# Hybrid RG-LRU / mLSTM layer: PSUM banks, VectorE's order and GpSimd's share changed in the first two tiles

### What is the reference?

```python
u = rmsnorm(x, pre_mix_gain)
p = u @ w_in                    # 1024 -> rg_x, rg_gate, q, k, v, o (512 each), i, f (4 each)
# channel group: conv over 4 tokens, two block-diagonal gates, linear recurrence
xc = conv4(rg_x);  r, i = sigmoid(xc @ Wr + br), sigmoid(xc @ Wi + bi)
a = exp(-8 * r * softplus(-lam));  h = scan(a, sqrt(1 - a*a) * i * xc)     # h_t = a_t h_{t-1} + b_t
y_rg = rmsnorm(h * gelu(rg_gate))
# 4 heads: k, q = silu(conv4(.)), log_f = log_sigmoid(f + bf), log_i = i + bi
# state C = sum over tokens of exp(decay + log_i - max) * k v^T, with a running max as stabiliser
y_ml = headnorm(sigmoid(o) * mlstm(q, k, v, log_i, log_f))
x = x + rmsnorm(concat(y_rg, y_ml) @ w_out)
x = x + rmsnorm(relu(rmsnorm(x) @ w_up) ** 2 @ w_down)
```

### Which lines change?

`first tile`: the second v job moves from bank unit[2] to the bank of `st_ps`, and waits for `rstd_copied`. VectorE evicts the second x job right behind the first and computes the gate values after it. The low part of the gate weights and the log1p series of the forget gates go from VectorE to GpSimd, with VectorE's reciprocal ahead of the series. `second tile`: the second and third job use unit[2] and `ri_ps[1]`, the spread of the inverse norms uses `ri_ps[0]`; the v jobs stand one before and one after the second pair of recurrence gates; the first job of the third tile runs ahead of the spread of that tile's norms; and the orders on ScalarE and VectorE are written out anew. From the third tile on the order is as before.

```diff
...
         kt_ps, st_ps, sm = ps[:, 5, :], ps[:, 6, :], ps[:, 7, :]
-        bc_ps = st_ps[:, 0:TS]
-        other_bank = {3: kt_ps, JOBS + 1: ri_ps[0], JOBS + 2: ri_ps[1]}
+        other_bank = {3: kt_ps, V_JOB + 1: st_ps, JOBS + 1: unit[2], JOBS + 2: ri_ps[1]}
+        def bc_ps(t):
+            return (ri_ps[0] if t == 1 else st_ps)[:, 0:TS]
         gate_ps = sm[:, 272:304].rearrange("p (c n) -> p c n", c=NCH)
...
+                def first_forget_gates():
+                    pool.wait_ge(sem("z_inverse"), 2)
+                    log1p(*(z[:, gate_cols] for z in (log_z, log_s, log_t, log_o)))
+                    link(nc.gpsimd.tensor_scalar(lf[:], gs[:, :, NG:], 0.0, None, ALU.min))
+                    link(nc.gpsimd.tensor_tensor(lf[:], lf[:], log_o[:, gate_cols].rearrange("p (c h) -> p c h", c=NCH), ALU.subtract))
+                    nc.gpsimd.tensor_scalar(lf[:], lf[:], valid[:, 0, 0:1], None, ALU.mult).then_inc(sem("lf_made"), 1)
                 decay_rates()
...
                 nc.gpsimd.tensor_copy(gate_hi[:], gate_raw[:]).then_inc(sem("gate_w_split"), 1)
+                pool.wait_ge(sem("gate_w_split"), 1)
+                nc.gpsimd.tensor_tensor(gate_lo[:], gate_raw[:], gate_hi[:].bitcast(F32), ALU.subtract).then_inc(sem("gate_w_split"), 1)
+                pool.wait_ge(sem("valid_in"), 32)
                 for t in range(NT):
                     high_of_xc(t, 0)
+                    if t == 0:
+                        first_forget_gates()
                     high_of_xc(t, 1)
...
                 def bank_of(n):
-                    if n in (JOBS + 1, JOBS + 2):
-                        pe.wait_ge(sem("ri_taken"), n - JOBS + 2)
+                    if n == V_JOB + 1:
+                        pe.wait_ge(sem("rstd_copied"), 1)
+                    elif n == JOBS + 1:
+                        pe.wait_ge(sem("proj_taken"), 3)
+                    elif n == JOBS + 2:
+                        pe.wait_ge(sem("ri_taken"), NG)
                     elif n > 3:
...
                         pe.wait_ge(sem("state_made"), 2 * t - 2)
+                    if t == 1:
+                        pe.wait_ge(sem("ri_taken"), NG - 1)
                     for c in range(NCH):
-                        ins = nc.tensor.matmul(bc_ps[:, c * P:(c + 1) * P], ones, diag_at[:, c, :], start=True, stop=True)
+                        ins = nc.tensor.matmul(bc_ps(t)[:, c * P:(c + 1) * P], ones, diag_at[:, c, :], start=True, stop=True)
                     ins.then_inc(sem("bc_mm"), 1)
...
                     pe.wait_ge(sem("xc_split"), n + 1)
-                    if t == 1:
-                        pe.wait_ge(sem("proj_taken"), JOBS + 2 + g % 2)
+                    if t == 1 and g == 0:
+                        pe.wait_ge(sem("rstd_copied"), 2)
+                    if t == 1 and g == 1:
+                        pe.wait_ge(sem("proj_taken"), JOBS + 3)
                     xh, xl = xc_hi[:, g // 2, g % 2, :], xc_lo[:, g // 2, g % 2, :]
...
                 job(1, 2)
-                for t in range(1, NT):
+                state_terms(0, 0)
+                job(1, 3)
+                decay_sums(1)
+                state_terms(0, 1)
+                recurrence_gates(1, 0)
+                recurrence_gates(1, 1)
+                largest_to_rows(1)
+                job(1, 4)
+                recurrence_gates(1, 2)
+                recurrence_gates(1, 3)
+                spread_stabiliser(1)
+                job(1, 5)
+                keys_to_tokens(1, 0)
+                job(2, 0)
+                spread_rstd(2)
+                gate_sums(2)
+                keys_to_tokens(1, 1)
+                for t in range(2, NT):
                     own = t == OWN
-                    if t > 1:
+                    if t > 2:
                         job(t, 0)
-                        state_terms(t - 1, 0)
-                        gates_to_tokens(t)
-                        job(t, 1)
-                        job(t, 2)
-                    else:
-                        state_terms(0, 0)
-                        job(1, 3)
+                    state_terms(t - 1, 0)
+                    gates_to_tokens(t)
+                    job(t, 1)
+                    job(t, 2)
                     decay_sums(t)
...
                     recurrence_gates(t, 1)
-                    if t > 1:
-                        job(t, 3)
+                    job(t, 3)
                     if own:
...
                         nc.scalar.activation(rstd_bc[:, t % 2, 0:HIST], rstd_bc[:, (t - 1) % 2, TS:XW], ACT.Copy)
-                    nc.scalar.activation(rstd_bc[:, t % 2, HIST:], bc_ps, ACT.Copy).then_inc(sem("rstd_copied"), 1)
+                    nc.scalar.activation(rstd_bc[:, t % 2, HIST:], bc_ps(t), ACT.Copy).then_inc(sem("rstd_copied"), 1)
...
                     act.wait_ge(sem("fa_made"), t + 1)
+                    if t == 1:
+                        act.wait_ge(sem("lf_made"), 1)
                     nc.scalar.activation(log_z[:, gate_cols], fa[:].rearrange("p c h -> p (c h)"), ACT.Exp, scale=-1.0).then_inc(sem("fz_made"), 1)
...
                 high_of_w(8)
+                first_tap(0, 0)
+                first_tap(0, 1)
+                gate_exp(0)
                 high_of_w(9)
-                first_tap(0, 0)
                 high_of_w(10)
-                gate_exp(0)
                 high_of_w(11)
-                first_tap(0, 1)
+                high_of_x(1)
                 first_tap(0, 2)
-                high_of_x(1)
                 recurrence(0, 0)
...
                 copy_keys(0, 1)
-                for t in range(1, NT):
+                first_tap(1, 0)
+                gate_exp(1)
+                square_tokens(2)
+                high_of_x(2)
+                first_tap(1, 1)
+                first_tap(1, 2)
+                recurrence(1, 0)
+                recurrence(1, 1)
+                first_tap(1, 3)
+                tanh_of_k(1, 0)
+                recurrence(1, 2)
+                recurrence(1, 3)
+                tanh_of_k(1, 1)
+                root_of_x(2)
+                input_roots(1, 0)
+                input_roots(1, 1)
+                copy_keys(1, 0)
+                decay_exps(1)
+                copy_rstd(2)
+                copy_gates(2)
+                copy_keys(1, 1)
+                for t in range(2, NT):
                     own = t == OWN
...
                     dve.wait_ge(sem("gate_tr"), t + 1)
+                    if t == 1:
+                        dve.wait_ge(sem("lf_made"), 1)
                     link(nc.vector.tensor_copy(g_lo[:], gate_ps[:, :, 8:16]))
...
-                def inverse_of_z(cols):
-                    dve.wait_ge(sem("lam_exp"), 1)
+                def inverse_of_z(cols, made):
+                    dve.wait_ge(sem(made), 1)
                     link(nc.vector.tensor_scalar(log_t[:, cols], log_z[:, cols], 2.0, None, ALU.add))
...
                         dve.wait_ge(sem("st_mm"), 2 * t - 2)
-                    src = unit[n % 3].rearrange("p (h e) -> p h e", h=NG)
+                    src = bank_at(n).rearrange("p (h e) -> p h e", h=NG)
                     dst = vk[:, t % 2, c, :, 0:HD]
...
                 link(nc.vector.tensor_scalar(half_ib[:], par[:, PAR["i_b"]:PAR["i_b"] + NG], 0.5, None, ALU.mult))
-                inverse_of_z(lam_cols)
+                inverse_of_z(lam_cols, "lam_exp")
                 def first_low(i):
...
                 convolve(0, 0)
+                convolve(0, 1)
                 dve.wait_ge(sem("valid_in"), 32)
                 gate_values(0)
-                dve.wait_ge(sem("gate_w_split"), 1)
-                nc.vector.tensor_tensor(gate_lo[:], gate_raw[:], gate_hi[:].bitcast(F32), ALU.subtract).then_inc(sem("gate_w_split"), 1)
+                low_of(8)
                 taps(0, 0)
-                convolve(0, 1)
-                low_of(8)
-                convolve(0, 2)
+                inverse_of_z(gate_cols, "fz_made")
                 low_of(9)
                 low_of_xc(0, 0)
+                convolve(0, 2)
                 low_of(10)
-                forget_gates(0)
                 taps(0, 1)
                 low_of(11)
+                low_of_x(1)
                 low_of_xc(0, 1)
-                low_of_x(1)
                 convolve(0, 3)
...
                 weighted_values(0, 1)
-                for t in range(1, NT):
+                convolve(1, 0)
+                gate_values(1)
+                recurrence(0, 0)
+                forget_gates(1)
+                state_update(0, 0)
+                taps(1, 0)
+                convolve(1, 1)
+                convolve(1, 2)
+                low_of_xc(1, 0)
+                taps(1, 1)
+                token_weights(1)
+                state_update(0, 1)
+                recurrence(0, 1)
+                low_of_xc(1, 1)
+                convolve(1, 3)
+                stabiliser(1)
+                taps(1, 2)
+                low_of_x(2)
+                gated_input(1, 0)
+                k_silu(1, 0)
```

(13 more changed lines are left out.)

### Where does the old version spend its time?

The page is one execution under the profiler, slowest core; times in us unless marked ns, Lnnn a source line. Parts: engine busy times, 40 slices in busy tenths (PEclk is TensorE's granted clock), DMA queues, the critical chain, the costliest instruction groups (busy, mean ns, idle before and its releaser), DMA issues.

```text
span 630.8 us, 10649 instructions; the slowest of 8 cores (628.4 to 630.8 us)
## 1 busy us (share of the span) xinstructions
PE 604.8 (96%) x3903; PEld 539.8 (86%) x3903; DVE 475.1 (75%) x1079; ACT 354.0 (56%) x657; POOL 18.6 (3%) x42
## 2 busy tenths in 40 slices
PE   3979989999999999999999999999899999999995
PEld 3969978998999989989989979877788888888884
DVE  4699797697695887876976989889976656665554
ACT  5678467366474583573652876675455544455432
POOL 3001000000000000000000000000000000000000
PEclk9989978999999999999999999999999999999998
DMA  8953011210110210110015212385565555555511
GB/s 220 333 176 129 7 67 69 68 57 14 68 69 1 68 69 0 68 69 1 2 60 176 72 64 69 112 256 203 165 216 183 200 199 187 179 175 196 200 68 67
DMA packets 18635, 72.54 MB, mean 115 GB/s; under 512 B 2580, under 2 KB 2580, under 8 KB 16536
## 3 DMA queue, kind: packets, MB, share of 16 engines
q1 hardware_dynamic: 18584, 71.87, 34.3%
HBM read 70.81 MB, written 1.05 MB: 114 GB/s over the span
## 4 chain that ended last, share of the span: by engine, by line
PE 84%; DVE 7%; DMA 4%; ACT 2%; issue 2%; SPq 1%; DVEq 0%; ACTq 0%
PE ps L466 62%; PE ps L778 9%; PE ps L779 4%; DMA wv_raw<-w_in 2%; PE ps L585 2%; PE ps L656 2%; DMA wx_raw<-w_in 2%; PE ps L642 1%; DVE xc L1420 1%; DVE dn_lo L1755 1%; ACT on_junk L1164 1%; PE ps L572 0%; DVE wout_lo L1367 0%; PE ps L766 0%; SPq L350 0%
## 5 line engine op out<-in xcount | busy, mean ns | idle before, releaser
L778 PE MATMUL ps<-v_hl,up_hi 128*128 128x512 f32 x240 | 85.7, 397 | 0.0
L1226 ACT ACTIVATE up_hi<-late_raw 128x1024 fp32r<-128x1024 f32 x32 | 34.0, 1061 | 68.4 <-PE ps L466 66.8
L779 PE MATMUL ps<-v_hl,up_lo 128*128 128x256 f32 x240 | 67.3, 280 | 0.0
L466 PE MATMUL ps<-x_hi,wx_hi 128*128 128x256 f32 x224 | 64.0, 286 | 0.0
L466 PE MATMUL ps<-x_hi,wk_hi 128*128 128x256 f32 x224 | 63.0, 281 | 0.0
L466 PE MATMUL ps<-x_lo,wx_hi 128*128 128x256 f32 x224 | 62.9, 281 | 0.0
L466 PE MATMUL ps<-x_lo,wk_hi 128*128 128x256 f32 x224 | 62.9, 281 | 0.0
L466 PE MATMUL ps<-x_hi,wx_lo 128*128 128x256 f32 x224 | 62.7, 280 | 0.0
L466 PE MATMUL ps<-x_hi,wk_lo 128*128 128x256 f32 x224 | 62.6, 280 | 0.0
L466 PE MATMUL ps<-wv_hi,x_hi 128*128 128x512 f32 x128 | 52.9, 413 | 3.7 <-DVE xbuf L1403 3.7
L1776 DVE TENSOR_TENSOR ff_lo<-ff_sq,ff_hi 128x256 fp32r<-128x256 f32 x32 | 13.6, 425 | 55.4 <-ACT ff_hi L1248 55.3
(11 more groups left out here) (322 smaller groups left out, 1687.7 us busy)
## 6 DMA issues: line engine op xcount, KB each, us to landing
late_raw<-w_up SPq DMA_DIRECT2D x32, 512.0 KB, 3.6
late_raw<-w_down SPq DMA_DIRECT2D x32, 512.0 KB, 4.5
x_tok<-xt SPq DMA_DIRECT2D x8, 1024.0 KB, 5.7
x_raw<-xw SPq DMA_DIRECT2D x7, 1040.0 KB, 5.7
late_raw<-w_in SPq DMA_DIRECT2D x9, 512.0 KB, 3.5
late_raw<-w_out SPq DMA_DIRECT2D x8, 512.0 KB, 5.0
wx_raw<-w_in SPq DMA_DIRECT2D x4, 512.0 KB, 9.0
wk_raw<-w_in SPq DMA_DIRECT2D x4, 512.0 KB, 10.9
```

Of the source, the lines that this page charges most:

```text
L466: ins = nc.tensor.matmul(out_, w, x, start=(start and z == 0), stop=(stop and z == len(pairs) - 1))
L778: nc.tensor.matmul(bank, up_hi[f % RING][:, c, :], v_hl[:, c, :], start=(c == 0), stop=False)
L779: ins = nc.tensor.matmul(bank[:, 0:TS], up_lo[f % RING][:, c, :], v_hl[:, c, 0:TS], start=False, stop=(c == KT - 1))
L1226: nc.scalar.activation(up_hi[f % RING][:], raw_slot(i)[:].rearrange("p (k n) -> p k n", n=P), ACT.Copy).then_inc(sem("up_high"), 1)
```

### What were the times without the change?

| | |
|---|---|
| time, median of 3 runs | 633.01 us (632.85 to 633.86) |
| profiled execution: its time | 632.68 us |
| its span on the slowest core | 630.8 us (cores 628.4 to 630.8 us) |
| busy | PE 604.8 us (96%), DVE 475.1 (75%), ACT 354.0 (56%), POOL 18.6 (3%) |
| PE's waits at 20 to 150 us | 4.5 us for evictions (longest 3.7), 1.4 us for `lf`, 0.5 us for `ti` |

### Did it help?

The edit hardly moved the run time (+0.38%).

The changed kernel takes 635.64 us (median of 6 runs, 634.88 to 636.42), the kernel before beside it 633.39 us (632.85 to 633.86): ratio 1.0038, 95% interval 1.0025 to 1.005. It is slower by about 2.3 us. Times here are medians of the runs in which no die ran at a lowered clock throughout; where a text says "measured once" there was one such run, and the traces carry more weight than its time.

What follows compares the result with a forecast made beforehand. TensorE was taken to be held back by VectorE in the first two tiles, later tiles bound by TensorE and unchanged. 633.0 less 1 (first tile) less 1 (second) gives 631.0, or 627.5 with GpSimd less hindered; forecast 630.8 us, range 627.2 to 633.8.

Steps and rivals of the forecast that it cites:

- half of it in the first tile: First tile: TensorE's v jobs start earlier, but it then waits for the forget series on GpSimd; gain about 1 us.
- The v jobs start up to 3.7 us earlier: First tile: second v bank free and second eviction earlier, v jobs start at 36.9 us; 3.7 us and 1.3 us clock open.
- The series on GpSimd ends at about 50.4 us: First tile: about 20 GpSimd instructions, 0.60 us each beside VectorE; TensorE wants the end at 46.7, a 3.7 us wait.
- The clock behind the wait takes some back: First tile: after TensorE's new 3.7 us wait for the forget series some clock is lost again; gain about 1 us.
- In the second tile TensorE's path gets 8 us shorter: Second tile: TensorE waits for VectorE's second weighted values (114.86 us); at most 2.2 us gained, clock takes 1.3, gain about 1.
- The way to slower: First tile: GpSimd instructions each take a whole VectorE operation, forget values 4 us later, about 635 us; chance of slower 0.12.

### Why was the prediction wrong?

The main cause of the loss is GpSimd's new work in the first tile. The log1p series of the forget gates, 20 tiny instructions, took 11.65 us there instead of 2.7 us in 13 instructions on VectorE, and TensorE waited 2.9 to 3.2 us for it with a lowered clock behind; GpSimd's subtraction of the gate weights held VectorE up besides. With both put back on VectorE the first tile's stretch on TensorE fell from 40.3 to 36.9 us, that of before, and the kernel from 2.3 us slower than the one before (635.6 us) to 1.6 us faster (631.5 us, one run); with the series alone put back it took 632.8 us (one run), with the subtraction alone 634.3 us. The forecast was 630.8 us, a gain of about 2 us, half of it in the first tile. The step that failed is that half: the first tile was to gain 1 us and lost 3.5 us on the median core. Point by point:

- *The v jobs start up to 3.7 us earlier, with 1.3 us of clock on top, and the wait for the series ends 1.4 us before the old schedule got there.* The gain was mis-sized. The figures came from core 2, the slowest of the profiled run of before, where the wait for the eviction was 3.7 us and the clock fell to 0.61. On five of the eight cores that wait was 2.1 us, and on core 4 the clock stayed at 1.00 behind it. On the median core the v jobs started 2.2 us earlier, with no clock to win. TensorE reached the sums of the forget gates 29.1 us after the first gate sums on core 2, but 26.2 us on the median core; the changed kernel needs 28.1 on its median core. Against core 2 that is 1.0 us won, close to the 1.4 forecast; against the median core 1.9 us lost. Nor does it hold from slowest core to slowest, which is what the time goes by: core 4 of the changed kernel needs 30.1 us, 1.0 more than core 2 before.
- *The series on GpSimd ends at about 50.4 us and TensorE waits 3.7 us for it.* The wait was 3.1 us on core 4, and 2.9 to 3.2 us on all. The end was 50.9 us on core 2 and 52.9 us on core 4. The length was about right, reckoned as one GpSimd instruction for each of VectorE's: 20 took 11.4 to 11.7 us on every core. On core 4 the series started late, 18.4 us after the first gate sums for 16.4 on core 2, behind the splits that GpSimd's subtraction had held up. The Trainium skill, page "SBUF — State Buffer", section "Who interferes with whom", says that a VectorE instruction with two SBUF inputs contends with a GpSimd instruction that reads SBUF, and that whichever issues first holds the other off until it has finished. The trace agrees that each engine holds up the other: a VectorE split of 0.75 us took 2.90 us beside GpSimd's 2.74 us subtraction, and a GpSimd instruction on 8 columns took 2.84 us beside VectorE's 2.31 us one. The recorded starts don't show who came first: that GpSimd instruction starts at 48.39 us in the trace, VectorE's at 48.82, and yet it was GpSimd's that was held up.
- *Left out:* what GpSimd's subtraction does to VectorE. Four splits of the k weights on VectorE took 5.7 us on core 4 (2.8 us on the slowest core with the subtraction back on VectorE), and with the subtraction put back alone the first tile was 1.0 us shorter. Left out, too, was the wait for the low parts of the v weights: two of 1.2 us on core 4. Even with series and subtraction back on VectorE they use up what the freed bank brings (first tile 36.9 us, before 36.8), as VectorE is no sooner done with these splits (25.4 us after the first gate sums, before 25.5).
- *The clock behind the wait takes some back.* Yes, and more than the 0.4 us that the forecast leaves for it: the stretch behind it was 12.2 us for 10.6, and the clock on core 4 was 0.68 from 54 to 56 us and 0.50 from 56 to 58.
- *In the second tile TensorE's path gets 8 us shorter, but VectorE lets it gain 2.2 us at most, less 1.3 us of clock.* The mechanism was right, the sizes not quite. TensorE came early and stood 4.55 us at the state terms (6 forecast). Up to there it had won 2.9 us on the median core, above the 2.2 us that were to be the most; 1.6 of them came ahead of the second tile's sums of the forget gates. The stretch behind the wait, with its lowered clock, took back 2.4 us and not 1.3. Net 0.5 us for the 1 us forecast. With the second tile's order alone changed the kernel took 632.2 us for 633.2 (ratio 0.9984, 0.9971 to 0.9997). With the second weighted values ahead of the two scans on VectorE the wait vanished, and the changed kernel took 629.5 us, 0.5% faster than before.
- *The way to slower:* GpSimd's instructions take a whole VectorE operation each, through the 2.3 us one too, and the time is 635 us. The time came out so (635.6 us), and a GpSimd instruction did last through the 2.3 us one (2.84 us). But that way asked for forget values 4 us later than reckoned, and they came 0.5 us later on core 2 and 2.5 us on core 4; the rest came from the points above, so that its time fits is partly luck. It had been given a chance of 0.12. With 26.2 us from the median core in place of 29.1 the same reckoning turns the 1 us gain of the first tile into a loss of 1.9 us, an estimate of about 634 us in all, so slower deserved more.

### What carries over to other kernels?

Read the stage that a change acts in on several cores, not on the slowest alone: the slowest core may be the one with a wait, or a lowered clock, that the others don't have, and after the change another core can be the slowest. Small dependent instructions on GpSimd beside a busy VectorE cost about one VectorE instruction each here, so a chain of 20 took 11.4 to 11.7 us; and a large one on GpSimd held VectorE up. The bank that came free earlier won nothing, as the next thing that TensorE needed came from an engine with as much to do as before. Where a shorter path on TensorE ends in a wait for another engine, ask which of that engine's work in front of the awaited result could stand behind it: here one line moved (the second weighted values, ahead of two scans) took the kernel from 635.6 to 629.5 us.

### What did the runs show that was not expected?

- The clock behind a wait doesn't follow from the wait alone. In the kernel before, a wait of 2.1 us on core 4 left it at 1.00 and one of 3.7 us on core 2 was followed by 0.61; after the change 0.50 followed the waits of 3.1 and 4.55 us on core 4, and TensorE worked at it for about 3.5 and 6 us. But with the series alone put back on VectorE, the same wait of 2.34 us was followed by 0.50 on core 0 and by 1.00 on core 2 of one execution. The wait on core 0 and on core 2, then the window from 52 to 54 us on each:

```profile
50.32 0.50 PE L478 MATMUL ps<-wv_hi,x_hi 128*128 128x512 f32 x1 [2.34 <-DVE wv_lo L1426]
50.81 0.50 PE L478 MATMUL ps<-wv_hi,x_hi 128*128 128x512 f32 x1 [2.34 <-DVE wv_lo L1426]
```

```profile
52.00:54.00 2.00, 2.00 (x7) 1.51 (x6) 1.39 (x4) 0.00 (x0) 0.97 (x1) 0.50 0.81 242
52.00:54.00 2.00, 1.88 (x9) 1.17 (x7) 1.42 (x2) 0.00 (x0) 1.47 (x1) 1.00 0.70 180
```

- A 128x1024 subtraction on GpSimd took 2.74 us, on VectorE 1.23 us. Beside the former a VectorE instruction of 0.75 us took 2.90 us, on three of the changed kernel's eight cores.
